# Stick-breaking attention: the sum over later keys as row 0 of the moving operand, in place of a second pair of matmuls

**Profile.** One profiled execution on the slowest core, in us unless ns is written; L12 is line 12 of the kernel. 1 busy time (PEld: TensorE's weight loads), 2 busy tenths in 40 slices (PEclk: granted clock), 3 DMA queues, 4 the chain that ended last, 5 costly groups with the idle time before them and its releaser, 6 DMA issues.

```text
span 449.2 us, 7998 instructions; the slowest of 8 cores (445.9 to 449.2 us)
## 1 busy us (share of the span) xinstructions
PE 438.9 (98%) x3160; PEld 404.7 (90%) x3160; DVE 235.0 (52%) x558; ACT 183.8 (41%) x377; POOL 13.5 (3%) x26
## 2 busy tenths in 40 slices
PE   6999999999999999999999999999999999999994
PEld 6789997799977999888999999999999999999993
DVE  1794715754134440266855767633217565556554
ACT  3973423323324223346445634413255434443444
POOL 1014000100000010000000000000000000000001
PEclk9999999999999999999999999999999999999998
DMA  7982040240101100220400199978999999999401
GB/s 192 352 274 77 1 142 0 95 165 24 48 0 48 47 2 1 95 93 1 154 37 1 31 314 316 359 251 254 263 331 300 287 306 316 314 317 329 170 1 47
DMA packets 21476, 71.34 MB, mean 159 GB/s; under 512 B 2424, under 2 KB 3868, under 8 KB 21440
## 3 DMA queue, kind: packets, MB, share of 16 engines
q1 hardware_dynamic: 21152, 70.32, 47.8%
q10 hardware_dynamic: 288, 0.52, 0.5%
HBM read 70.31 MB, written 0.52 MB: 158 GB/s over the span
## 4 chain that ended last, share of the span: by engine, by line
PE 95%; DMA 2%; ACT 1%; DVE 1%; SPq 0%; issue 0%; DVEq 0%
PE PS L1291 20%; PE PS L1272 15%; PE PS L1316 10%; PE PS L1494 9%; PE PS L1507 9%; PE PS L1531 7%; PE PS L1245 4%; PE PS L1473 3%; PE PS L1443 3%; PE PS L1358 3%; PE PS L1431 3%; DMA XT<-in_xt 2%; PE PS L1414 2%; PE PS L1458 2%; PE PS L1389 2%; PE PS L1306 2%
## 5 line engine op out<-in xcount | busy, mean ns | idle before, releaser
L1291 PE MATMUL PS<-WA,HT 128*128 128x256 f32 x768 | 96.8, 284 | 0.0
L1291 PEld LDWEIGHTS PS<-WA,HT 128*128 128x128 f32 x768 | 93.0, 188 | 1.9 <-issue 1.2
L1272 PE MATMUL PS<-HT,WA 128*128 128x512 f32 x288 | 70.9, 398 | 0.0
L1272 PEld LDWEIGHTS PS<-HT,WA 128*128 128x128 f32 x288 | 53.1, 188 | 12.8 <-issue 0.7
L1531 PE MATMUL PS<-WA,GH 128*128 128x512 f32 x132 | 35.5, 407 | 0.0
L649 ACT ACTIVATE WA<-RA 128x1024 fp32r<-128x1024 f32 x20 | 21.1, 1057 | 32.2 <-DMA RA<-in_weights 11.8
L1494 PEld LDWEIGHTS PS<-H,RBW 128*128 128x128 f32 x256 | 31.1, 190 | 1.3
L1494 PE MATMUL PS<-H,RBW 128*128 128x130 f32 x256 | 31.3, 275 | 0.0
L1507 PE MATMUL PS<-H,RBW 128*128 128x128 f32 x256 | 31.2, 275 | 0.0
L1316 PEld LDWEIGHTS PS<-HQ,RA 128*128 128x128 f32 x256 | 30.2, 190 | 0.5
L1316 PE MATMUL PS<-HQ,RA 128*128 128x130 f32 x256 | 30.6, 274 | 0.0
(11 more groups left out here) (157 smaller groups left out, 650.2 us busy)
## 6 DMA issues: line engine op xcount, KB each, us to landing
RBW<-in_weights SPq DMA_DIRECT2D x72, 512.0 KB, 6.6
RA<-in_weights SPq DMA_DIRECT2D x48, 512.0 KB, 5.3
XT<-in_xt SPq DMA_DIRECT2D x7, 512.0 KB, 11.3
RA<-in_weights SPq DMA_DIRECT2D x4, 256.0 KB, 9.2
XO<-in_xt SPq DMA_DIRECT2D x1, 520.0 KB, 12.1
BT<-in_rel_win SPq DMA_DIRECT2D x1, 512.0 KB
GF<-in_norm_final_g SPq DMA_DIRECT2D x1, 512.0 KB, 8.0
XT<-in_xt ACTq DMA_DIRECT2D x1, 256.0 KB, 6.2
```

Source lines behind the costliest of these rows:

```text
L1272: last = pe.matmul(bank(groups[g][4]), w[:, i, k, :], HT[:, j, k, c * 512:(c + 1) * 512], start=k == 0 and i == j, stop=k == KT - 1 and i ...
L1291: last = pe.matmul(PS[:, groups[g][4], x * 256:(x + 1) * 256], HT[:, j, 4 * kh + k, kt * P:(kt + 1) * P], w[:, i, k, :], start=kh == 0 and ...
```

**Old kernel.**

| | us |
|---|---|
| time, median of 3 runs (lowest to highest) | 451.34 (451.25 to 451.69) |
| the profiled execution's own time | 450.89 |
| its span (cores 445.9 to 449.2) | 449.2 |
| TensorE matmuls busy | 438.9 (98%) |
| VectorE busy | 235.0 (52%) |
| ScalarE busy | 183.8 (41%) |
| GpSimd busy | 13.5 (3%) |

**Task.**

```python
def stick_breaking_attention(q, k, v):
    """A[t,s] = beta[t,s] * prod_{s<j<t}(1-beta[t,j]), s < t."""
    ...
        z = jnp.einsum('bqhd,bkhd->bhqk', qb, kb).astype(jnp.float32) * scale
        ...
        log_beta = jax.nn.log_sigmoid(z)
        log_keep = jnp.where(causal, jax.nn.log_sigmoid(-z), 0.0)
        after = lax.cumsum(log_keep, axis=3, reverse=True) - log_keep
        w = jnp.where(causal, jnp.exp(log_beta + after), 0.0)
        outs.append(jnp.einsum('bhqk,bkhd->bqhd', w, vb.astype(jnp.float32)))
```

**Patch.** The prefix matmuls go. In their place, after the suffix matmuls of a tile, VectorE reads row 0 of bank 6, which is the total over this and all later keys of the pair of heads (plus the tile's own sp of key 0, whose row the carried total had taken, except in a pair's first tile), into CY; ScalarE rounds it into row 0 of the next tile's first part, and GpSimd puts the remainder into row 0 of the second part. Row 0 of `suffix` is all ones, so the carried total reaches every key of the next tile; its own key 0 is put right by GpSimd, which takes sp off row 0 of z (ZC). The first tile of a pair of heads uses the plain triangle, `within`. The suffix matmuls now wait for the carried row, and AB has four buffers instead of two.

```diff
-        prefix = sbuf(ctx, "prefix", [P, P], f32r)
+        within = sbuf(ctx, "within", [P, P], f32r)
...
-        AB = sbuf(three, "AB", [P, 2, 2 * Q])
+        AB = sbuf(three, "AB", [P, 4, 2 * Q])
+        CY = sbuf(three, "CY", [1, 2, 2 * Q])
...
+        def carried(x):
+            return x - x // KT
...
+                act.activation(within[:, :], tri[:, :], ACT.Copy).then_inc(s_tri, 1)
                 act.activation(suffix[:, :], tri[:, :], ACT.Copy).then_inc(s_tri, 1)
-                act.activation(prefix[:, :], tri[:, :], ACT.Copy, scale=-1.0, bias=1.0).then_inc(s_tri, 1)
+                act.wait_ge(s_tri, 3)
+                act.activation(suffix[0:1, :], ones[0:1, :], ACT.Copy).then_inc(s_tri, 1)
...
# ScalarE, at the end of its step s
+                    if 0 <= s < NT and tiles[s][1]:
+                        x = s + 1
+                        act.wait_ge(b_ct, carried(x))
+                        act.wait_ge(b_sl, x + 1)
+                        act.activation(SPR[0:1, x % 4, 0, :], CY[:, x % 2, :], ACT.Copy).then_inc(b_ch, 1)
...
# VectorE, step s
-                        if x >= 2:
-                            dve.wait_ge(b_sl, x - 1)
+                        if x >= 4:
+                            dve.wait_ge(b_sl, x - 3)
+                            if carried(x - 4):
+                                dve.wait_ge(b_zf, carried(x - 4))
...
                         dve.wait_ge(b_ti, s + 1)
+                        if tiles[s][1]:
+                            n = carried(s + 1)
+                            if n > 2:
+                                dve.wait_ge(b_cl, n - 2)
+                            to, total = CY[:, (s + 1) % 2, :], PS[0:1, 6, 0:2 * Q]
+                            if tiles[s][1] == KT - 1:
+                                dve.tensor_copy(to, total).then_inc(b_ct, 1)
+                            else:
+                                dve.tensor_tensor(to, total, AB[0:1, s % 4, :], ALU.add).then_inc(b_ct, 1)
+                        if tiles[s][1] < KT - 1:
+                            dve.wait_ge(b_zf, carried(s))
...
# GpSimd, step s
+                def sb(s):
+                    if 0 <= s < NT and tiles[s][1]:
+                        x = s + 1
+                        pool.wait_ge(b_ch, carried(x))
+                        pool.tensor_tensor(SPR[0:1, x % 4, 1, :], CY[:, x % 2, :], SPR[0:1, x % 4, 0, :].bitcast(f32),
+                                           ALU.subtract).then_inc(b_cl, 1)
+                    if 0 <= s + 2 < NT and tiles[s + 2][1] < KT - 1:
+                        x = s + 2
+                        pool.wait_ge(b_sp, x + 1)
+                        pool.tensor_tensor(ZC[0:1, x % 4, :], ZC[0:1, x % 4, :], AB[0:1, x % 4, :],
+                                           ALU.subtract).then_inc(b_zf, 1)
...
# TensorE, step s
-                    if 0 <= s - 1 < NT and tiles[s - 1][1] > 0:
-
-                        pe.wait_ge(b_ar, s)
-                        for h in range(2):
-                            pe.matmul(bank(6, 2 * Q), prefix[:, :], SPR[:, (s - 1) % 4, h, :], start=False,
-                                      stop=True, skip_group_check=True)
                     if 0 <= s < NT:
                         first = tiles[s][1] == KT - 1
                         pe.wait_ge(b_sl, s + 1)
-                        if first:
-
-                            pe.wait_ge(*((b_ar, s) if s else (n_rt, 2)))
+                        pe.wait_ge(*((b_ar, s) if s else (n_rt, 2)))
+                        if not first:
+                            pe.wait_ge(b_cl, carried(s))
                         for h in range(2):
-                            last = pe.matmul(bank(6, 2 * Q), suffix[:, :], SPR[:, s % 4, h, :],
-                                             start=first and h == 0, stop=True, skip_group_check=True)
+                            last = pe.matmul(bank(6, 2 * Q), (within if first else suffix)[:, :], SPR[:, s % 4, h, :],
+                                             start=h == 0, stop=h == 1)
                         last.then_inc(b_ti, 1)
```

More of the change, by code:

```diff
@@ L278, in build @@
         b_sh, b_sl, b_ti = sem("b_sp_hi"), sem("b_sp_lo"), sem("b_suffix")
+        b_ct, b_ch, b_cl, b_zf = sem("b_carry"), sem("b_carry_hi"), sem("b_carry_lo"), sem("b_z_fixed")
         b_ar, b_we = sem("b_arg"), sem("b_weight")
@@ L771, in sb @@
                         act.wait_ge(b_ab, x + 1)
-                        act.activation(AB[:, x % 2, :], AB[:, x % 2, :], ACT.Exp, scale=-1.0).then_inc(b_e, 1)
+                        act.activation(AB[:, x % 4, :], AB[:, x % 4, :], ACT.Exp, scale=-1.0).then_inc(b_e, 1)
                     if 0 <= s - 1 < NT:
@@ L779, in sb @@
                         act.wait_ge(b_e, x + 1)
-                        act.activation(AB[:, x % 2, :], AB[:, x % 2, :], ACT.Ln, bias=1.0).then_inc(b_ln, 1)
+                        act.activation(AB[:, x % 4, :], AB[:, x % 4, :], ACT.Ln, bias=1.0).then_inc(b_ln, 1)
+                    if 0 <= s < NT and tiles[s][1]:
[3 more added lines that the diff above has]
+                        act.activation(SPR[0:1, x % 4, 0, :], CY[:, x % 2, :], ACT.Copy).then_inc(b_ch, 1)
                 def y_last():
@@ L1047, in sb @@
                         dve.wait_ge(*z_read(x))
-                        if x >= 2:
-                            dve.wait_ge(b_sl, x - 1)
-                        dve.tensor_scalar(AB[:, x % 2, :].bitcast(dt.int32), ZC[:, x % 4, :].bitcast(dt.int32),
+                        if x >= 4:
+                            dve.wait_ge(b_sl, x - 3)
+                            if carried(x - 4):
+                                dve.wait_ge(b_zf, carried(x - 4))
+                        dve.tensor_scalar(AB[:, x % 4, :].bitcast(dt.int32), ZC[:, x % 4, :].bitcast(dt.int32),
                                           0x7FFFFFFF, None, ALU.bitwise_and).then_inc(b_ab, 1)
@@ L1061, in sb @@
                         dve.wait_ge(b_ln, x + 1)
-                        dve.scalar_tensor_tensor(AB[:, x % 2, :], ZC[:, x % 4, :], 0.0, AB[:, x % 2, :],
+                        dve.scalar_tensor_tensor(AB[:, x % 4, :], ZC[:, x % 4, :], 0.0, AB[:, x % 4, :],
                                                  ALU.max, ALU.add).then_inc(b_sp, 1)
@@ L1066, in sb @@
                             dve.wait_ge(b_ti, x - 2)
-                        dve.tensor_copy(SPR[:, x % 4, 0, :], AB[:, x % 2, :]).then_inc(b_sh, 1)
+                        dve.tensor_copy(SPR[:, x % 4, 0, :], AB[:, x % 4, :]).then_inc(b_sh, 1)
                         dve.wait_ge(b_sh, x + 1)
-                        dve.tensor_tensor(SPR[:, x % 4, 1, :], AB[:, x % 2, :], SPR[:, x % 4, 0, :].bitcast(f32),
+                        dve.tensor_tensor(SPR[:, x % 4, 1, :], AB[:, x % 4, :], SPR[:, x % 4, 0, :].bitcast(f32),
                                           ALU.subtract).then_inc(b_sl, 1)
@@ L1206, in final @@
                     pool.tensor_tensor(ZG, ZR[:, 512:1024], GF[:, 512:1024], ALU.mult).then_inc(o_g, 1)
-                run = {"zero_q": zero_q, "final": final}
+                def sb(s):
[9 more added lines that the diff above has]
+                                           ALU.subtract).then_inc(b_zf, 1)
+                run = {"zero_q": zero_q, "sb": sb, "final": final}
                 for step in steps:
@@ L1421, in sb @@
                             wait_turned(5)
-                            pe.wait_ge(s_tri, 3)
+                            pe.wait_ge(s_tri, 4)
                         if j == KT - 1:
```

**Outcome.** The edit cost 1.6% of the run time.

The changed kernel takes 458.97 us (median; 458.15 to 459.26), the kernel before beside it 451.44 us: a ratio of 1.0157, 95% interval 1.0141 to 1.0173, so 7.1 us slower. The forecast was 3.5 us faster, and the time lies outside its range.

What follows compares the result with a forecast made beforehand. The prediction took TensorE to bound the stick-breaking steps: 6.4 us saved by removed matmuls, less 2.6 us in double steps and 0.3 us for odd delays, made -3.5 us, so 447.8 us, range 445.2 to 453.0.

Steps and rivals of the forecast that it cites:

- -6.4 + 2.9 = -3.5 us: Whole kernel: 6.4 us saved by removed matmuls, against 2.6 us lost in double steps and 0.3 us for odd delays.
- TensorE bounds the stage: Stick-breaking steps: TensorE sets the time, busy 98% of the span, and no matmul there waits for another engine.
- 28 pairs at 0.23 us: Prefix matmul pairs removed from 28 of 32 tiles: each worth 0.23 us, together 6.4 us.
- GpSimd takes 0.65 to 0.8 us: GpSimd's remainder in the carry chain: 0.65 to 0.8 us, scaled from 1268 ns for 512 columns.
- the chain of 1.65 to 1.8 us: VectorE total, ScalarE rounding, GpSimd remainder between suffixes: fits narrowly into the 2.05 us before TensorE wants the next.
- VectorE's added work is 0.43 us: VectorE's new read of the total: 0.43 us, fitting into its idle 0.95 us before the suffix ends.
- odd delays: An allowance of 0.3 us in the sum, with no place named.
- Double steps: Two places where two steps follow one projection piece: TensorE would stand some 1.3 us at each, 2.6 us in all.
- The strongest other side: GpSimd at 1.8 us, chain 2.8 us: late steps lose 0.75 us each, double ones 4.6 us; about 458.5 us; slower 0.24.

Runs made afterwards that it cites:

- GpSimd's work on VectorE: The changed kernel with both GpSimd instructions moved to VectorE, everything still computed; 453.11 us, ratio 1.0042 to the kernel before.

**Why the prediction was wrong.**

**The main cause.** The change carries the total from tile to tile by a chain: VectorE reads it behind the suffix matmuls, ScalarE rounds it, GpSimd puts in the remainder. A second GpSimd instruction, outside the chain, takes sp off row 0 of z. The two small GpSimd instructions that the change adds to each step hold up two instructions of VectorE that it didn't touch (the rounding of the softplus takes 656 ns in place of 297, the subtraction behind it 799 ns in place of 430), and VectorE had no room for that. Leaving both out (ScalarE writes zeros in place of the one in the chain, which is then about 0.35 us shorter) brought the time from 458.97 to 450.77 us, by ratios to the kernel before from 1.0157 to 0.9999, which is 7.1 us. Leaving out only the one that is not in the chain, the subtraction from z, gave 454.16 us: 3.9 us come back with the chain as it was, by the holding alone. The rest of the balance: the removed matmuls alone gave 6.3 us (445.14 us with no carry at all), and the carry through VectorE and ScalarE took 6.3 us again (450.77 us). So -6.3 + 6.3 + 7.1 = +7.1 us. The forecast was -6.4 + 2.9 = -3.5 us: it had no term for the 7.1 us, and it put the carry itself at less than half of what it cost.

Where in the stage it was lost, on core 5, from the spacing of the suffix matmuls. A loss is the spacing less that of before, with 0.24 us added where a pair was removed; the tiles are numbered from 0, and step n is that from tile n - 1 to tile n:

| us lost in steps | changed kernel | z subtraction left out | no GpSimd | GpSimd's work on VectorE | no carry |
|---|---|---|---|---|---|
| 1 to 3 | 2.0 | 3.9 | 0.7 | 0.8 | 0.0 |
| 4 to 7 | 2.7 | 1.9 | 1.5 | 1.7 | 0.0 |
| 13, 15, 17 (two steps behind one piece) | 4.2 | 3.7 | 2.6 | 3.1 | -0.1 |
| 18 to 31 (late) | 4.5 | 0.9 | 0.0 | 1.1 | 0.0 |
| others | 0.2 | 0.2 | 0.2 | 0.2 | 0.2 |
| all, less 28 x 0.24 saved | +6.9 | +3.9 | -1.7 | +0.3 | -6.6 |

Point by point:

- **TensorE bounds the stage, and 28 pairs at 0.23 us are worth 6.4 us: right.** With the carry left out whole, the kernel is 6.3 us faster.
- **GpSimd takes 0.65 to 0.8 us, and the chain of 1.65 to 1.8 us fits into a late step: right as far as the chain's own length goes.** GpSimd's instructions took 0.74 and 0.79 us, the ScalarE link, for which the forecast had no row of ScalarE, 0.42 us, and the chain in a late step 1.68 us. It begins late where VectorE is late.
- **VectorE's added work is 0.43 us and fits into its idle 0.95 us: wrong, and this is the step that failed.** The read of the total costs 0.33 us from start to start, but the rounding and the subtraction of the softplus became 0.36 and 0.37 us longer. From one read of the total to the next VectorE needs 3.05 us in a late step with one gate read, with no idle time left; before, the same work took 3.07 us less 1.10 us idle, so 1.97 us. TensorE's step is now 2.83 us. VectorE falls behind by 0.2 us in such a step, until the carried row comes too late, or TensorE needs another result read out of PSUM first (it waits 0.86 us for an attention result and 0.33 us for one of the projection there). That is 4.5 us in the late steps, for which the forecast had nothing but 0.3 us for "odd delays".
- **The forecast looked at each engine's own instructions and gave the two engines no effect on each other.** Two GpSimd subtractions that nobody needs, put into 28 steps of the kernel before on tiles of their own, stretch VectorE's subtraction from 430 to 798 ns, and its absolute value from 293 to 426 ns on the mean. They leave the time where it was (451.19 us), since VectorE had slack there: its idle time ahead of the suffix read fell from 28.2 to 12.1 us. Over the stage that adds 16 us to VectorE's instructions on core 5, where the changed kernel adds 23 us, so most of the contention is there without the change; what makes it cost time is that the change takes the slack away as well, by 0.33 us for the read and by the 0.24 us by which TensorE's step is shorter. The Trainium skill, "SBUF — State Buffer", section "Who interferes with whom", gives a rule for this: a VectorE instruction with two SBUF inputs contends with a GpSimd instruction that reads SBUF, one in a two-port mode contends with GpSimd too, and whoever issues first gets the shared port pair for its whole instruction. For VectorE's side the traces agree: the subtraction (two SBUF inputs) and the rounding (SBUF to SBUF) are held where they begin second (0.85 and 0.72 us), the rounding is not where it begins 0.05 us first (0.30 us), and a read of a PSUM and an SBUF input passes at 0.28 us. That the rounding runs in a two-port mode no trace says, and that GpSimd is blocked in its turn isn't seen: its instruction that began 0.05 us behind a rounding of 0.30 us took 0.85 us on the mean, the one behind it 0.81 us.
- **Double steps (two steps behind one projection piece) lose 1.3 us each, 2.6 us in all: right in kind, short in number and size.** There are three such places and not two (before, the second suffix pair follows the first by 1.28, 1.28 and 1.27 us), and TensorE loses 1.2 to 1.7 us at each, 4.2 us. With both GpSimd instructions left out, and with a chain about 0.35 us shorter, 2.6 us remain: here the length of the chain does matter.
- **Steps 1 to 7 were left out.** They lose 4.7 us on core 5, and 2.2 us with both GpSimd instructions left out. In steps 1 to 3 ScalarE runs in order, and ahead of the carried row stand the rounding of a weight block that waits for its DMA and the work queued behind it. On core 5 of the changed kernel (ScalarE and TensorE rows of the timeline):

```profile
201.85 1.06 ACT L655 ACTIVATE WA<-RA 128x1024 fp32r<-128x1024 f32 x1 [3.05 <-DMA RA<-in_weights]
...
204.78 0.40 ACT L793 ACTIVATE SPR<-CY 1x260 fp32r<-1x260 f32 x1
...
206.13 0.48 PE L1446 MATMUL PS<-SPR,suffix 128*128 128x260 f32 x2 [1.69 <-POOL SPR L1238]
```

  The kernel before has the same wait, 3.63 us long, and TensorE doesn't notice it, since no suffix matmul needed ScalarE's newest work. It does now. What this costs differs from core to core, and nothing else in the stage does by more than 0.3 us: steps 1 to 3 lose 0.8 to 3.3 us in the changed kernel, and 0.2 to 2.1 us with both GpSimd instructions left out. There core 5 gains 1.7 us over the whole stage, core 0, whose TensorE waits 1.82 us at this place, 0.3 us. On the changed kernel's slowest core, core 3, TensorE waited 2.22 us here and ran at half its clock (granted 0.50) from 206.8 to 210.2 us, so that its loss is the largest. The wait, and a window of that stretch (us, then busy us and instructions of each engine, granted clock, DMA share, GB/s):

```profile
206.09 0.48 PE L1446 MATMUL PS<-SPR,suffix 128*128 128x260 f32 x2 [2.22 <-POOL SPR L1238]
```

```profile
208.00:210.00 2.00, 2.00 (x6) 1.60 (x5) 1.97 (x6) 1.31 (x4) 0.81 (x2) 0.50 0.00 0
```
- **The strongest other side was given as 458.5 us, near the measured 458.97 us, but by a mechanism that didn't occur.** It took a GpSimd instruction of 1.8 us and a chain of 2.8 us; the traces have 0.74 us and 1.68 us. That its time came near is chance.

What stays open: the 7.1 us of GpSimd's two instructions are not split exactly between held VectorE instructions and GpSimd's longer link in the chain. Outside steps 1 to 3 the eight cores agree: leaving out the subtraction from z alone gives back 4.7 to 5.0 us on each, with the chain as it was, and leaving out both 7.0 to 7.3 us. In the late steps the holding has nearly all (4.5 us falls to 0.9 us with the chain as it was); in the double steps the shorter chain of the kernel without GpSimd's instructions has a share that was not measured by itself. By which waits steps 4 to 7 lose their 2.7 us, and why the kernel without GpSimd's instructions gains nothing on the median (450.77 us) though all eight cores in its trace gain 0.3 to 2.2 us in this stage, was not followed further.

**What to carry to other kernels.**

An instruction given to an idle engine is not free for its neighbours: look at what VectorE does while a GpSimd instruction would run, count the instructions that it can hold up as lasting to its end, and ask whether VectorE has the slack. Count an engine's load by the distances between the starts of its instructions over one whole round of the loop, and compare it with the round that the change leaves to the bounding engine, not with the round of before. And a new dependence of the bounding engine on a chain through several in-order engines picks up every wait that stands in their queues, also those that cost nothing so far.

**What the runs showed of the hardware that was not expected.**

- A row of 1 x 260 elements is no cheap row: VectorE's read of it took 0.41 us, as long as its read of all 128 rows (0.40 us), and GpSimd's subtraction 0.74 us, where its 128 x 512 one (1268 ns) scales to 0.64 us at 260 columns.
- Whether VectorE is held goes by who begins first, not by the kind of instruction alone: the same rounding took 0.72 us when GpSimd had begun ahead of it, and 0.30 us when it was 0.05 us ahead of GpSimd.
- After a wait of 2.10 us for the carried row, TensorE was granted half its clock (the 1.2 GHz level) for about 3.4 us. This is core 5 of the run with the subtraction from z left out, by windows (us, then busy us and instructions of each engine, granted clock, DMA share, GB/s):

```profile
203.00:205.00 2.00, 0.00 (x0) 0.01 (x1) 1.97 (x5) 2.00 (x8) 0.72 (x1) 1.00 0.00 0
205.00:206.00 1.00, 0.98 (x5) 1.00 (x6) 0.97 (x3) 0.37 (x2) 0.00 (x0) 0.53 0.00 0
206.00:207.00 1.00, 1.00 (x5) 0.88 (x4) 1.00 (x3) 0.00 (x0) 0.00 (x0) 0.50 0.00 0
207.00:208.00 1.00, 1.00 (x4) 0.73 (x3) 0.96 (x4) 0.80 (x2) 0.31 (x1) 0.50 0.00 0
208.00:209.00 1.00, 1.00 (x5) 0.81 (x4) 0.96 (x3) 1.00 (x5) 0.45 (x1) 0.77 0.00 0
```

  The twelve projection matmuls behind it spread over 3.96 us in place of 3.15 us, and step 3 of that run took 5.50 us in place of 3.99. The length of the wait alone doesn't decide it: waits of 1.69 and 2.10 us in the changed kernel (cores 5 and 7) and of 2.34 us in this run (core 7) left the clock at 1.00. So a stall can cost more than its own length, and both the 454.16 us of this run and the slowest core of the changed kernel's trace hold some of this.
